# Retention: the state part of the output as one 128-wide product per head pair, and the scores from two 64-row halves of the array

### Which function is being tuned?

```python
def retention_chunk(state, q, k, v):
    ...
    scores = jnp.einsum('bihd,bjhd->bhij', q, k) * decay[None]
    o = jnp.einsum('bhij,bjhv->bihv', scores, v)
    q_decay = jnp.exp((i[:, None] + 1.0) * log_g[None, :]).astype(q.dtype)
    o = o + jnp.einsum('bihd,bhdv->bihv', q, state) * q_decay[None, :, :, None]
    k_decay = jnp.exp((c - 1.0 - i)[:, None] * log_g[None, :]).astype(k.dtype)
    new_state = state * jnp.exp(c * log_g).astype(state.dtype)[None, :, None, None] \
        + jnp.einsum('bjhd,bjhv->bhdv', k * k_decay[None, :, :, None], v)
    return o, new_state
```

### What was edited?

The zeroed copy of k is gone. ScalarE makes one plain copy `k_turned` of the transposed keys (one instruction per chunk, not two), and each score product takes its 64 rows of k and of q alone, in partitions 0 to 63 for an even head and 64 to 127 for an odd one, with the two halves alternating. In the output the decayed q of a head pair is multiplied once with both heads' states side by side (128 columns), where it was multiplied once per head (64 columns each); the products of scores and values are added to it per head.

```diff
-    ktz = m.put("kt_zeroed", [P, H, P])
+    kt = m.put("k_turned", [P, 4, P])
...
-                            nc.gpsimd.memset(ktz[:], 0.0).then_inc(state_set, 1)
...
-                                pool.wait_ge(state_set, 4)
+                                pool.wait_ge(state_set, 3)
...
                         nc.scalar.activation(qt[:], view(s.ps[:, 3, :], [P, 4], [1, P]), ACT.Copy).then_inc(r_qt, 1)
-                        for e in range(2):
-                            at = slice(HD * e, HD * e + HD)
-                            nc.scalar.activation(ktz[at, e:H:2, :], view(s.ps[at, 4, :], [P, 4], [1, P]), ACT.Copy).then_inc(r_qt, 1)
+                        nc.scalar.activation(kt[:], view(s.ps[:, 4, :], [P, 4], [1, P]), ACT.Copy).then_inc(r_qt, 1)
...
             def score(t):
-                pe.wait_ge(r_qt, 3 * (t + 1))
+                pe.wait_ge(r_qt, 2 * (t + 1))
...
-                for e in range(2):
-                    for j in range(4):
-                        last = nc.tensor.matmul(s.ps[:, 5 + e, P * j:P * j + P], ktz[:, 2 * j + e, :], qt[:, j, :], start=True, stop=True)
-                    last.then_inc(r_scored, 1)
+                for j in range(4):
+                    for e in range(2):
+                        at = slice(HD * e, HD * e + HD)
+                        last = nc.tensor.matmul(s.ps[:, 5 + e, P * j:P * j + P], kt[at, j, :], qt[at, j, :], start=True, stop=True)
+                        if j == 3:
+                            last.then_inc(r_scored, 1)
...
-                for h in range(H):
-                    out = s.ps[:, 7, HD * h:HD * h + HD]
-                    nc.tensor.matmul(out, scd[:, h, :], vr[:, c % 2, HD * h:HD * h + HD], start=True, stop=False)
-                    last = nc.tensor.matmul(out, qdt[:, c % 2, h // 2, :], state[:, h, :], start=False, stop=True)
+                for j in range(4):
+                    pair = state[:, 2 * j:2 * j + 2, :].rearrange("p a d -> p (a d)")
+                    nc.tensor.matmul(s.ps[:, 7, P * j:P * j + P], qdt[:, c % 2, j, :], pair, start=True, stop=False)
+                    for h in (2 * j, 2 * j + 1):
+                        last = nc.tensor.matmul(s.ps[:, 7, HD * h:HD * h + HD], scd[:, h, :], vr[:, c % 2, HD * h:HD * h + HD], start=False, stop=(h == 2 * j + 1))
```

More of the change, by code:

```diff
@@ L817, in _ @@
                             dve.wait_ge(r_out, t - 1)
-                        dve.wait_ge(r_qt, 3 * t + 1)
+                        dve.wait_ge(r_qt, 2 * t + 1)
                         nc.vector.tensor_tensor(qdt[:, t % 2, :, :], view(s.ps[:, 3, :], [P, 4], [1, P]), qdec[:], ALU.mult).then_inc(r_qdt, 1)
@@ L906, in turn_ret @@
                     pe.wait_ge(r_qdt, t)
-                    pe.wait_ge(r_qt, 3 * t)
+                    pe.wait_ge(r_qt, 2 * t)
                 for bank, src in ((3, s.qr), (4, s.kr)):
@@ L917, in score @@
                 else:
-                    pe.wait_ge(state_set, 4)
+                    pe.wait_ge(state_set, 3)
                     pe.wait_ge(parts_kept, KIND.index("vr"))
```

### Where does the old version spend its time?

One profiled execution on the slowest core, in us unless ns is written; L12 is line 12 of the kernel. 1 busy time (PEld: TensorE's weight loads), 2 busy tenths in 40 slices (PEclk: granted clock), 3 DMA queues, 4 the chain that ended last, 5 costly groups with the idle time before them and its releaser, 6 DMA issues. The chain is left out here.

```text
span 983.7 us, 15654 instructions
## 1 busy us (share of the span) xinstructions
PE 926.9 (94%) x5293; PEld 705.9 (72%) x5293; DVE 504.9 (51%) x1079; ACT 314.3 (32%) x699; POOL 191.3 (19%) x235
## 2 busy tenths in 40 slices
PE   7999989999999989999879998999999998999998
PEld 6676769998878777778579775666666665667784
DVE  4774253346344665450156357776666754564522
ACT  4222031223132334242110255555655553311100
POOL 1222222333102221110053102111011012343000
PEclk8999999999999999999979869999999999999999
DMA  7305811000621021312495410000000006788631
GB/s 263 132 17 117 213 42 46 2 1 1 233 115 49 22 65 47 106 43 94 114 207 154 104 47 22 22 22 22 1 22 1 22 18 219 225 224 294 207 103 48
DMA packets 90894, 91.13 MB, mean 93 GB/s; under 512 B 27630, under 2 KB 69534, under 8 KB 90454
## 3 DMA queue, kind: packets, MB, share of 16 engines
q1 hardware_dynamic: 70402, 71.60, 24.1%
q10 hardware_dynamic: 16700, 9.36, 3.5%
q0 software_dynamic: 3712, 9.17, 3.2%
HBM read 75.51 MB, written 23.49 MB: 101 GB/s over the span
## 5 line engine op out<-in xcount | busy, mean ns | idle before, releaser
L887 PE MATMUL ps<-w_high,x_high 128*128 128x512 f32 (+1 forms) x520 | 204.6, 393 | 2.3 <-DVE w_low L618 2.3
L889 PE MATMUL ps<-w_high,x_low 128*128 128x512 f32 (+1 forms) x520 | 199.8, 384 | 0.0
L888 PE MATMUL ps<-w_low,x_high 128*128 128x512 f32 (+1 forms) x520 | 199.3, 383 | 0.0
L887 PEld LDWEIGHTS ps<-w_high,x_high 128*128 128x128 f32 x520 | 98.1, 189 | 33.9 <-issue 12.9
L889 PEld LDWEIGHTS ps<-w_high,x_low 128*128 128x128 f32 x520 | 97.7, 188 | 20.9
L888 PEld LDWEIGHTS ps<-w_low,x_high 128*128 128x128 f32 x520 | 98.0, 188 | 18.9
L1718 PE MATMUL ps<-k_high,q_stack 128*128 128x512 f32 (+3 forms) x192 | 77.3, 406 | 12.1 <-DVE a_stats L1603 11.9
L399 POOL TENSOR_TENSOR stats<-stats,small 128x8 f32<-128x8 f32 (+3 forms) x35 | 41.7, 1190 | 213.9 <-DVE stats L670 159.3
L1718 PEld LDWEIGHTS ps<-k_high,q_stack 128*128 128x128 f32 x192 | 38.4, 200 | 53.2 <-DVE a_stats L1603 27.9
L1760 PE MATMUL ps<-weights_turned,v_nat 128*64 128x512 f32 x264 | 71.4, 622 | 0.0
L1719 PE MATMUL ps<-k_low,q_stack 128*128 128x512 f32 (+3 forms) x192 | 66.6, 354 | 0.0
(11 more groups left out here) (340 smaller groups left out, 1597.9 us busy)
## 6 DMA issues: line engine op xcount, KB each, us to landing
w_raw<-in_w_in SPq DMA_DIRECT2D x48, 256.0 KB, 4.4
tmp_skew<-tmp_table SPq DMA_DIRECT2D x8, 576.0 KB
bias_full<-tmp_skew SPq DMA_DIRECT2D x8, 512.0 KB, 5.0
w_out_raw<-in_w_out SPq DMA_DIRECT2D x16, 256.0 KB, 4.7
y_rows_in<-tmp_y SPq DMA_DIRECT2D x8, 512.0 KB, 4.5
x_rows<-in_x_prompt SPq DMA_DIRECT2D x8, 512.0 KB, 5.6
out_y_prompt<-out_rows SPq DMA_DIRECT2D x8, 512.0 KB, 5.4
x_tile<-in_x_prompt SPq DMA_DIRECT2D x6, 512.0 KB, 3.9
```

What stands on the lines that cost most here:

```text
L887: nc.tensor.matmul(out, s.xh[:, k, rows], s.wh[:, k, 0:w], start=(k == 0), stop=False)
L888: nc.tensor.matmul(out, s.xh[:, k, rows], s.wl[:, k, 0:w], start=False, stop=False)
L889: ins = nc.tensor.matmul(out, s.xl[:, k, rows], s.wh[:, k, 0:w], start=False, stop=(k == KT - 1))
```

### What were the times without the change?

| | us |
|---|---|
| median of 3 runs | 987.4 |
| the runs | 986.57 to 987.48 |
| profiled execution, first to last instruction | 983.7 |
| TensorE matmul busy in it | 926.9 (94%) |
| VectorE busy | 504.9 (51%) |
| ScalarE busy | 314.3 (32%) |
| GpSimd busy | 191.3 (19%) |

### What did the forecast say?

The prediction took TensorE to bound the kernel through the retention chunks; 7.0 (output) + 3 (scores) + 0.6 (first wait) - 1 (switching and slack), about 9.5 us, gave 978.0 us, range 973.0 to 982.5.

### Faster or slower?

The kernel now needs 1.2% less time.

The changed kernel takes 974.98 us (median of 4 runs, 971.76 to 977.67), against 986.99 us before (4 runs, 983.73 to 987.48): a ratio of 0.988, 95% interval 0.9857 to 0.9904, or 12.0 us less (9.5 to 14.1 by the interval). Single runs of the changed kernel lie up to 6 us apart, and the mean granted TensorE clock goes with them (0.975 in the shortest, 0.965 in the two longest); the two profiled executions differ by 7.7 us (983.7 and 976.0), and the one after the change was the longest of its four. Of all the timed runs one, of the kernel with the scores' change alone, is slow (4990.87 us, for a reason that nothing here shows) and is left out. Stretches inside the retention chunks, where the granted clock is 1.00 in every kernel here, can be read to a tenth of a microsecond: from the second chunk on, the repeats of a chunk in one kernel differ by at most 0.03 us.

The account below looks back on a forecast made before the run.

Parts of the forecast that it names:

- about 9.5 us of gain: Whole kernel: the sum 7.0 + 3 + 0.6 - 1 us, giving 978 us.
- passes are taken out of a stream that never waits: Retention chunks: TensorE waits 2.9 us in all, so passes taken out shorten the kernel nearly one for one.
- the output's 8 passes fewer a chunk: Output of each retention chunk: 24 passes instead of 32, at 0.11 us each, saving 7.0 us over 8 chunks.
- VectorE, which now gets both halves of the scores together: Retention chunks: scaled scores are used a chunk later, so the later handover costs nothing except perhaps in the first chunk.
- the single copy of the keys: Before the first scores: one copy of the keys takes about 0.6 us off TensorE's first wait of 1.1 us.
- the scores gain 3 us: Score passes on half the rows: full overlap would save 7.1 us, no overlap nothing; 3 us taken as an estimate.
- switching and slack: Switching between half and full array, and slack lost where the next group's weights are split: about 1 us taken off the gain.
- half-array passes might not pipeline at all: Score passes: each takes its whole 275 ns instead of 111, giving about 1001 us; chance of any slower result 0.06.

### Why was the prediction right, and which term was mis-sized?

The prediction said 978.0 us, 973.0 to 982.5, and about 9.5 us of gain. Measured were 974.98 us and 12.0 us of gain. The main cause: TensorE, busy in 98.2 of the 99.6 us of the retention stage (the eight chunks, from the first transpose to behind the last output), had work taken out of its stream. Eight fewer of the 32 output passes in each chunk made the stage 7.1 us shorter, and score passes that run in pairs, one on each half of the array, with a shorter first wait, 4.8 us: 11.9 us together.

- That passes are taken out of a stream that never waits, so that the end moves one for one: right. The stage went from 99.62 to 87.72 us, and the timed difference was 12.0 us (9.5 to 14.1 by its interval).
- That a pass costs 0.11 us whether it has 64 or 128 columns, so that the output's 8 passes fewer a chunk are worth 7.0 us: right. The output of a chunk went from 3.49 to 2.60 us. With the output's change alone the stage was 7.1 us shorter and the kernel took 977.2 us, 0.9907 of before (0.9878 to 0.9937).
- That VectorE, which now gets both halves of the scores together, holds nobody up: right. No wait on its scaled scores is among TensorE's waits after the change.
- That the single copy of the keys takes 0.6 us off the first wait: right, 1.1 to 0.5 us.
- **That the scores gain 3 us, because two passes of one product follow each other on one half and so less than half the overlap comes about: mis-sized.** With the scores' change alone the stage was 4.8 us shorter, 0.6 of it the first wait, and the kernel took 981.5 us, 0.9949 of before. The overlap is complete once it is under way: with 8, 16 and 32 passes in a piece (score passes with nothing between them) the scores take 0.64, 1.09 and 1.99 us, which is 0.056 us a pass beside a fixed 0.19 us a piece, half of the 0.111 of a full-height pass; single passes start in pairs 0.007 us apart, a pair every 0.112 us. So 16 passes a chunk shed 0.89 us, 7.1 us over 8 chunks. It hangs on the order of the products: with the same products one half after the other the scores took 1.64 us a chunk and 4.3 us of the gain were gone. The 64 rows by themselves gave nothing: within one half those passes started 0.111 to 0.113 us apart. The Trainium skill, "TensorE: Matmul & The Clock Gate", section "LDWEIGHTS (loading the stationary operand)", says that a weight load costs by its columns and not by its rows. By that rule halving the rows alone would not shorten the scores' loads; the trace agrees nearly, 188 ns recorded for a load of 64 rows and 192 ns for one of 128.
- **That switching and slack cost about 1 us: mis-sized too, the other way.** Slack cost nothing (from the sample rows to the next group's first product it was 1.83 us in both kernels), but each piece on half arrays costs 0.39 us: 0.19 in the piece itself and about 0.1 at each neighbour. With the scores cut into two pieces a chunk grew by that 0.39 us. Over 8 chunks it is 3.1 us. For the scores together, 7.1 off, 3.1 on and 0.6 off is 4.6 us, measured 4.8.
- That these make about 9.5 us: in part luck. The prediction took 4.1 us too little for the overlap and 2.1 us too little for switching. The two errors partly cancel, and the 2.0 us that remain are most of the 2.4 us by which the sum fell short of the stage's 11.9.
- That half-array passes might not pipeline at all (1001 us): did not happen; their starts lie 0.056 us apart on average though each has a recorded duration of 272 ns.

### What carries over to other kernels?

Where TensorE never waits, count its passes: a short fp32 product cost by the pass here, 0.11 us with 64 moving columns and with 128, so two products that share a stationary operand and are 64 columns wide are worth joining into one 128 wide. What sets the 0.11 us is not shown; every stationary operand among these passes had 128 columns. Products with 64 rows can be run in pairs, one on each half of the array, but the stream must alternate between the halves, and the pieces must be long enough to carry a fixed cost of 0.39 us each: here 8 passes in a piece about break even (8 x 0.055 us saved; with two pieces of 8 a chunk took 11.71 us, against 11.79 with the output's change alone, whose scores are at full height), and 16 gained 0.5 us (11.32). Read such costs from the starts of neighbouring groups in the timeline, since recorded durations of overlapping passes say nothing of the pace.

### What did the hardware show that was not expected?

Two passes of one fp32 product on the same half do not stop the other half from keeping up: the pace fell to half, 0.056 us from 0.111. And going over from the full array to halves is not free: where the scores follow the projection products, the weight loads stand idle 0.36 us ahead of them with no releaser shown (2.5 us in 7 chunks). The rows of the weight loads, each behind the last projection product ahead of them, before and after the change:

```profile
189.65 0.39 PE L889 MATMUL ps<-w_high,x_low 128*128 128x512 f32 x1
189.71 1.92 PEld L924 LDWEIGHTS ps<-qt,kt_zeroed 128*128 128x128 f32 x16
193.95 0.40 PE L886 MATMUL ps<-w_high,x_low 128*128 128x512 f32 x1
194.28 0.97 PEld L922 LDWEIGHTS ps<-qt,k_turned 64*128 64x128 f32 x16 [0.36 <-issue]
```

Before, the loads began 0.17 us ahead of the first score product (189.71 and 189.88); after, both begin at 194.28. The idle time is not itself the price: the score products start 0.33 us behind the last projection product (193.95 to 194.28) and not 0.23 (189.65 to 189.88), which is 0.1 us, and the second of two pieces in a chunk, which follows the state's sum, has no such entry in the list of waits and costs its 0.39 us all the same. The kernel with one half after the other has the same 2.5 us in 7 chunks, so it belongs to going over and not to alternating.

The Trainium skill, "TensorEngine Tiling (Array Packing)", section "Key Properties", says that a change of tiling mode drains TensorE, and that different tiles can load and multiply in parallel. Both agree with these traces: the idle 0.36 us of loads and the late start of the products on either side of a piece, and the pairs of passes within it; that the lost time is this drain is inferred, since the trace names no releaser.
